# Hybrid RWKV-7 layer on eight cores: group norm's affine step moved to ScalarE, constants loaded later, last tile by halves, new orders on all engines

## The edit

Four things. In `gfin`, VectorE's two operations per head pair (times weight plus bonus, then plus bias times gate) become one ScalarE operation per head pair (times weight plus bias), one addition of the bonus over 512 columns and one multiplication by the gate over 512 columns. The bf16 constants CB are loaded in two parts: the identity ahead of tile 1, the rest behind input block 6, with the gate's LoRA weight, the pool weight and its scale; their first users wait for the new semaphores, and VectorE's copy GLO moves from `wl` 0 to `wl` 1. The last of the 17 final norms is done in two halves of 512 columns, with two stores. The lists of all engines are rewritten; their kinds and counts stay but for `gfin` on ScalarE.

```diff
         def sync_program(sp):
             sp.dma_start(out=pcol[:], in_=pcol_d[:, :]).then_inc(d_par.sem, 16)
-            for ti in range(2):
-                sp.dma_start(out=xin[ti][:, :], in_=x_d[ti * 128:(ti + 1) * 128, :]).then_inc(d_xin[ti].sem, 16)
-            sp.dma_start(out=CB[:, :], in_=cst_d[:, :]).then_inc(d_cst.sem, 16)
+            sp.dma_start(out=xin[0][:, :], in_=x_d[0:128, :]).then_inc(d_xin[0].sem, 16)
+            sp.dma_start(out=identb, in_=cst_d[:, 0:128]).then_inc(d_cst.sem, 16)
+            sp.dma_start(out=xin[1][:, :], in_=x_d[128:256, :]).then_inc(d_xin[1].sem, 16)
             for b, c0 in enumerate(BLOCKS):
...
                 if b == 0:
                     sp.dma_start(out=stgp3[1][:, :], in_=lora12_d[:, :]).then_inc(d_stp[1].sem, 16)
-                    for k, dst in enumerate((identf, honesf, restart)):
-                        sp.dma_start(out=dst[:], in_=cstf_d[...]).then_inc(d_cf.sem, 16)
                 elif b == 1:
+                    sp.dma_start(out=honesf[:], in_=cstf_d[:, 128:256]).then_inc(d_cf.sem, 16)
+                    sp.dma_start(out=restart[:], in_=cstf_d[:, 256:256 + ST]).then_inc(d_cf.sem, 16)
+                elif b == 6:
+                    sp.dma_start(out=CB[:, 128:], in_=cst_d[:, 128:]).then_inc(d_csr.sem, 16)
                     sp.dma_start(out=stgp3[2][:, :], in_=glora_d[:, :]).then_inc(d_stp[2].sem, 16)
-                elif b == 3:
                     sp.dma_start(out=psrow[:], ...)
                     sp.dma_start(out=stgp3[0][:, :]...)
-                elif b == 6:
+                elif b == 8:
                     sp.dma_start(out=X1s[0:NS, :], in_=xs_d[:, :]).then_inc(d_xs.sem, 16)
+                    sp.dma_start(out=identf[:], in_=cstf_d[:, 0:128]).then_inc(d_idf.sem, 16)
...
                 elif kind == "gfin":                      # VectorE
                     pb = h4(PS[B.bank(p)][:, :])
-                    dve.wait_ge(*DVE_VAR.at(i, "t1"))
+                    dve.wait_ge(*DVE_CB.at(i, "cb"))
+                    dve.tensor_tensor(out=T1[:], in0=T1[:], in1=Cb[i % 2][:], op=ALU.add)._wait_ge(*ACT_FIN.at(i, "a3")).then_inc(DVE_FIN.sem, 1)
                     if i >= 2:
                         dve.wait_ge(*PE_OUT.at(i - 2, "o1"))
-                    for hp in range(4):
-                        dve.scalar_tensor_tensor(out=T1[:, hp, :], in0=T1[:, hp, :], scalar=LNG8(hp), in1=Cb[i % 2][:, hp, :], op0=ALU.mult, op1=ALU.add)...
-                        if hp == 0:
-                            dve.wait_ge(*PE_GATE.at(i, "g"))
-                        dve.scalar_tensor_tensor(out=mixT[i % 2][:, hp, :], in0=T1[:, hp, :], scalar=LNBc(hp), in1=pb[:, hp, :], op0=ALU.add, op1=ALU.mult)...
+                    dve.wait_ge(*PE_GATE.at(i, "g"))
+                    dve.tensor_tensor(out=mixT[i % 2][:], in0=T1[:], in1=pb, op=ALU.mult)._wait_ge(*DVE_FIN.at(i, "s")).then_inc(DVE_FIN.sem, 1)
...
+                elif kind == "gfin":                      # ScalarE
+                    for hp in range(4):
+                        act.activation(out=T1[:, hp, :], in_=T1[:, hp, :], func=AF.Identity, scale=LNG8(hp), bias=LNBc(hp))._wait_ge(*DVE_VAR.at(i, "t1")).then_inc(ACT_FIN.sem, 1)
...
+                    if i == NTILE:                        # ScalarE, y
+                        act.activation(out=xb16[i % 2][:, 0:512], in_=X1[t][:, 0:512], func=AF.Square, scale=1.0 / 32, accum_out=rsd[:, 0:1])...
+                        act.activation(out=yrs[:, t:t + 1], in_=rsd[:, 0:1], func=AF.Identity, bias=epsc[:, 2:3])...
+                        act.activation(out=xb16[i % 2][:, 512:], in_=X1[t][:, 512:], func=AF.Square, scale=1.0 / 32, accum_out=yssq[:, t:t + 1])...
+                        act.wait_ge(*ACT_YL.at(0, "e0"))
+                        act.activation(out=yrs[:, t:t + 1], in_=yssq[:, t:t + 1], func=AF.Ln, bias=yrs[:, t:t + 1])...
...
+                    if i == NTILE:                        # VectorE, y
+                        dve.scalar_tensor_tensor(out=xa[:, 0:512], in0=xa[:, 0:512], scalar=yrs[:, t:t + 1], in1=GF[:, 0:512], op0=ALU.mult, op1=ALU.mult)...
+                        dve.scalar_tensor_tensor(out=xa[:, 512:], in0=xa[:, 512:], scalar=yrs[:, t:t + 1], in1=GF[:, 512:], op0=ALU.mult, op1=ALU.mult)...
...
         RUN = {                                           # the start of VectorE's list; all five are new
             "DVE": """
-                wi wl norm*2 wi ts lora wi ts wi ts cum ts wl ts wi ts cum ts wi ts pre wi ts*2 pre ts wi ts s_norm wi ts cum ts cum pre wo pre neu wo amat wo norm tr norm ts lora ts neu s_tr s_pool
+                norm*2 wi ts*2 wl wi lora wi ts wi ts*2 wi cum ts*2 wi cum ts pre ts*2 wi cum wi pre ts*2 wi ts s_norm ts wl wo cum wo pre*2 amat gbn norm*2 wo ts*2 s_tr s_z neu*2 lora ts tr ts neu
...
```

More of the change, by code:

```diff
@@ L421, in build_program @@
         PE_VAR = steps("pe_var", ["v"]); ACT_VAR = steps("act_var", ["ln", "rs"]); DVE_VAR = steps("dve_var", ["t1"])
-        PE_GATE = steps("pe_gate", ["g"]); DVE_FIN = steps("dve_fin", [f"{k}{hp}" for hp in range(4) for k in "sg"])
+        PE_GATE = steps("pe_gate", ["g"]); ACT_FIN = steps("act_fin", [f"a{hp}" for hp in range(4)]); DVE_FIN = steps("dve_fin", ["s", "g3"])
         PE_OUT = steps("pe_out", ["o0", "o1"]); DVE_OUT = steps("dve_out", ["o0", "o1"]); ACT_OUT = steps("act_out", ["sq"])
@@ new lines, in build_program @@
+                gfin band neu sig*2 out sig neu kk ts*2 x neu gvar ts*2 neu ts*2 kk sa amat ts neu m ts tr ts x neu gfin ts kk neu sa mixp gbn m out norm*2 gbn neu ts neu kk gvar ts*2 u x neu amat sa
+                ts tr m neu sig gfin x neu sig u sa neu sig*2 out ts neu m neu kk ts*3 gvar ts*2 tr kk band amat x neu*2 ts gbn neu sa neu gfin m x ts neu sa kk ts neu out kk m neu mixp gvar norm ts x
+                amat u norm s_pmix tr ts neu sa ts m u gfin ts neu gbn x sig ts neu sig*3 sa neu kk neu m ts out x gvar neu ts*2 tr band amat mixp ts kk sa gbn neu ts*2 neu ts m gfin kk neu x ts*2 out
@@ new lines, in build_program @@
+                neu sa norm ts norm neu m u kk gvar ts u ts neu tr x gbn ts amat sa sig neu m sig neu gfin x band ts sa neu m sig*2 neu out kk ts neu ts neu x gvar ts sa ts*3 kk amat gbn ts neu m ts
+                tr x ts neu ts sa gfin kk m mixp neu norm x neu out norm kk gvar ts neu ts u neu ts sa amat ts gfin neu m tr x u sa neu m neu sig*2 neu band sig out sig neu gbn ts kk ts amat ts gvar
+                neu x neu ts tr ts kk sa ts*2 neu ts m kk gfin ts x neu sa mixp ts out m neu gbn norm*2 x neu kk gvar ts u amat ts neu ts gbn sa tr m ts gfin neu x sa neu ts u ts neu m sig neu sig*2
@@ new lines, in build_program @@
+                out kk neu band ts neu sig ts x amat sa kk gvar neu s_yT ts gfin tr m ts neu out kk x neu ts*4 sa neu m mixp plt neu kk s_out neu x amat gvar gbn neu sa gfin gbn neu m neu x neu out
+                neu h2 sa tr m neu gvar h2 tr x amat h2 sa h2 gfin neu m x neu sa gbn up neu m out x neu gvar h2 neu up h2 neu gbn up gfin h2 sa up*2 m up x ups h2*2 sa up m up gvar out up gfin up fin
+                out dn*2 h2 dn*2 up h2 up dns up*2 h2*2 up*2 dn h2 dn*2 up h2 dn up*3 h2 up h2 up*3 dn up dn up dn up*2 dn up*5 dn up*2 dn*3 up*5 dn up dn up dn*2 ups up*7 dn*2 up dn up*3 dn up*3 dn
@@ L478, in build_program @@
+                up dn up dn up*2 dn up*6 dn up dn*3 up*7 dn*2 up dn up*2 dn up*4 dn up dn up ups dn*2 up*5 dns up dn*2 up*3 dn up dn up dns up*4 dn*2 ups up*2 dn up dn up*3 dns dn up dn up*2 dn*2 up*5
+                dn up*2 dn*2 xs dn up*7 dn*2 up dn*2 up*6 dn*4
             """,
             "DVE": """
-                wi wl norm*2 wi ts lora wi ts wi ts cum ts wl ts wi ts cum ts wi ts pre wi ts*2 pre ts wi ts s_norm wi ts cum ts cum pre wo pre neu wo amat wo norm tr norm ts lora ts neu s_tr s_pool
@@ new lines, in build_program @@
+                s_pool neu wo ts cum neu wo ts neu cum ts*2 pre ts neu wo tr s_bh ts pre m amat ts cum ts gbn s_kk pre ts neu norm ts neu s_st1 norm cum neu m ts gvar wo neu pre neu tr lora ts m amat
+                s_st2 wo ts*2 neu gfin neu m neu cum s_st1 out neu s_st2 neu ts*2 pre ts neu ts cum gvar ts neu ts amat pre m ts cum tr ts*2 neu gfin ts neu gbn cum pre out norm*2 gbn neu m neu ts
+                s_st1 gvar pre ts neu amat tr neu ts lora m ts neu gfin neu s_st2 out neu ts cum m neu ts*3 pre cum ts*2 tr gvar amat neu*2 s_st1 gbn neu pre m ts neu gfin cum neu ts cum pre ts out
@@ new lines, in build_program @@
+                neu m pre neu norm amat ts gvar norm tr s_pmix s_st2 ts*2 lora m neu gfin ts neu gbn ts neu s_st1 neu cum neu s_st2 m ts out pre neu*2 tr ts cum ts amat gvar ts cum gbn pre neu ts*3 m
+                gfin pre ts s_st1 neu ts out neu cum norm neu ts norm s_st2 pre m ts neu tr lora ts gvar gbn amat m neu ts gfin neu s_st1 cum ts neu s_st2 m out neu ts neu cum neu ts pre ts gvar ts*3
```

(56 more changed lines are left out.)

63 lines of the change are left out of this document (13 added, 50 removed).

## The computation

```python
h = rmsnorm(x, norm1_g);  proj = h @ w_in                  # 1024 -> 512 (pool) + 1792 (rwkv)
pool_out = pool_mixer(proj[..., :512])                      # trailing means of 2/4/8/16, per-group map
# rwkv: token shift, lora gates, decay, then per head, step by step:
S = S * w_t + (S @ aa_t) bb_t + v_t k_t;   y_t = S @ r_t
mu, var = mean(y), mean((y - mu)**2)                        # group norm, per head
y = ((y - mu) * rsqrt(var + GN_EPS)).reshape(B, T, 512) * ln_x_g + ln_x_b
y = (y + sum(r * k * r_k) * v) * g
x = x + concat(pool_out, y) @ w_out
x = x + square(relu(rmsnorm(x, norm2_g) @ w_up)) @ w_down
y_prompt = rmsnorm(x, norm_f_g)                             # and the same for the decode rows, and the states
```

## The kernel as it stood

| | |
|---|---|
| time, median of 3 runs | 997.5 us |
| the profiled execution's own time, and its span | 998.36 us, 996.8 us |
| spans of the eight cores | 988.5 to 996.8 us |
| busy over the span: TensorE, VectorE, ScalarE, GpSimd | 908.6, 634.5, 542.9, 179.4 us |
| the same from 550 to 750 us (MLP), of 200 us | 197.93, 80.64, 54.46, 0.00 us |
| the same from 0 to 50 us | 20.55, 29.90, 24.36, 9.03 us |
| granted clock 0 to 50, 50 to 100, 200 to 300 us | 0.94, 0.85, 0.98 |
| DMA share and rate 0 to 50 us | 0.90, 254 GB/s |
| VectorE 128x512 f32 from PSUM (L1260), from SBUF (L1383) | 682 ns, 777 ns |
| ScalarE 128x512 f32 from SBUF (L1512) | 630 ns |
| last tile: add, square, ln, exp, scale | 0.76, 1.16, 0.30, 0.21, 1.28 us |

### Profiler output for the unedited kernel

One profiled execution on the slowest core, in us unless ns is written; L12 is line 12 of the kernel. 1 busy time (PEld: TensorE's weight loads), 2 busy tenths in 40 slices (PEclk: granted clock), 3 DMA queues, 4 the chain that ended last, 5 costly groups with the idle time before them and its releaser, 6 DMA issues.

```text
span 996.8 us, 28729 instructions; the slowest of 8 cores (988.5 to 996.8 us)
## 1 busy us (share of the span) xinstructions
PE 908.6 (91%) x11747; PEld 534.6 (54%) x11824; DVE 634.5 (64%) x1306; ACT 542.9 (54%) x1102; POOL 179.4 (18%) x247
## 2 busy tenths in 40 slices
PE   1689898989999899998799999999999999999997
PEld 1446666566766666666564545444444445545443
DVE  2975999789989999889764454334324343333457
ACT  2668979678898878886566222311231111242345
POOL 0221535335253534233010000000000000000000
PEclk9869999999999999999999999999999999999999
DMA  9844132221133212024644852223133111110115
GB/s 256 251 158 115 50 108 66 66 90 41 42 111 108 66 45 87 6 76 135 222 153 155 254 193 67 85 64 106 56 95 104 48 38 46 62 43 1 64 66 210
DMA packets 38315, 99.94 MB, mean 100 GB/s; under 512 B 5372, under 2 KB 15514, under 8 KB 38170
## 3 DMA queue, kind: packets, MB, share of 16 engines
q1 hardware_dynamic: 38186, 98.11, 31.1%
HBM read 78.71 MB, written 19.85 MB: 99 GB/s over the span
## 4 chain that ended last, share of the span: by engine, by line
PE 64%; DVE 12%; issue 8%; ACT 8%; DMA 7%; SPq 1%; POOL 0%; DVEq 0%; ACTq 0%; POOLq 0%
PE ps L1095 21%; PE ps L1075 20%; PE ps L876 6%; PE ps L1056 3%; DMA stgm<-w_down 2%; PE ps L833 2%; DVE QB L1244 1%; DMA stgp<-g_lora_up 1%; PE ps L787 1%; PE ps L969 1%; PE ps L950 1%; PE ps L957 1%; DVE UB L1239 1%; DMA X<-x 1%; ACT L1485 1%
## 5 line engine op out<-in xcount | busy, mean ns | idle before, releaser
L1095 PE MATMUL ps<-WDN,actT 128*128 128x512 bf16 x998 | 225.2, 379 | 3.4 <-ACT WDN L1430 1.9
L1075 PE MATMUL ps<-H2T,WUP 128*128 128x512 bf16 x1001 | 226.5, 379 | 1.6 <-issue 0.5
L1532 ACT ACTIVATE rl<-ps 128x512 bf16<-128x512 f32 x128 | 74.8, 595 | 279.3 <-PE ps L1075 188.5
L1095 PEld LDWEIGHTS ps<-WDN,actT 128*128 128x128 bf16 x1024 | 99.7, 98 | 121.6 <-issue 2.4
L1075 PEld LDWEIGHTS ps<-H2T,WUP 128*128 128x128 bf16 x1024 | 99.3, 98 | 117.8 <-issue 0.3
L1299 DVE TENSOR_TENSOR actT<-rl 128x512 bf16<-128x512 bf16 x128 | 53.1, 426 | 169.7 <-PE ps L1095 107.9
L1313 DVE SCALAR_TENSOR_TENSOR X<-ps,rs,X 128x512 f32<-128x512 f32 x128 | 92.5, 747 | 84.7 <-PE ps L1095 84.7
L876 PE MATMUL ps<-hT,WIN 128*128 128x257 bf16 x896 | 122.4, 288 | 21.0 <-DVE hT L1152 9.3
L876 PEld LDWEIGHTS ps<-hT,WIN 128*128 128x128 bf16 x896 | 86.9, 102 | 44.1 <-issue 10.1
L1462 ACT ACTIVATE TMP<-ps,pder 128x256 f32<-128x256 f32 x112 | 52.8, 476 | 41.9 <-PE ps L876 41.2
L1244 DVE TENSOR_TENSOR QB<-ps,QB 128x512 bf16<-128x512 f32 x80 | 54.6, 683 | 13.5 <-PE ps L969 13.1
(11 more groups left out here) (261 smaller groups left out, 1626.0 us busy)
## 6 DMA issues: line engine op xcount, KB each, us to landing
stgm<-w_up SPq DMA_DIRECT2D x32, 512.0 KB, 4.0
stgm<-w_down SPq DMA_DIRECT2D x32, 512.0 KB, 4.1
stgw<-w_in SPq DMA_DIRECT2D x9, 1024.0 KB, 11.7
xin<-x SPq DMA_DIRECT2D x16, 512.0 KB, 5.7
xo<-x SPq DMA_DIRECT2D x16, 512.0 KB, 4.0
x<-xo SPq DMA_DIRECT2D x16, 512.0 KB, 5.0
X<-x SPq DMA_DIRECT2D x16, 512.0 KB, 5.7
y<-X SPq DMA_DIRECT2D x16, 512.0 KB, 2.7
```

The lines of the kernel that those rows point to most:

```text
L1075: o = pe.matmul(pb[:, :], lhsT=WUP[fb % 2][:, c, fc * 128:(fc + 1) * 128], rhs=H2T[g][:, c, :], start=(c == 0), stop=(c == 7))
L1095: o = pe.matmul(pb[:, :], lhsT=actT[:, fc, k * 128:(k + 1) * 128], rhs=WDN[fb % 2][:, fc, dh * 512:(dh + 1) * 512], start=(fc == 0), stop= ...
L1532: act.activation(out=rl[o % 2][:, :], in_=PS[B.bank(p)][:, :], func=AF.Relu)._wait_ge(*PE_UP.at(o, "p")).then_inc(ACT_UP.sem, 1)
```

## A guess before measuring

From about 50 to 500 us no engine alone was taken to set the pace, with the MLP behind keeping TensorE full. Terms for middle, start and end: 997.5 - 6 - 3 - 0.8 = about 988 us, range 978 to 998.

## On the chip

Run time went up by 1.0%.

The changed kernel takes 1009.2 us, median of four runs, against 997.45 us before: the ratio is 1.0103, with a 95% interval of 1.0078 to 1.0128. It is about 1% slower. The ratios leave out the runs in which the four cores of one half of the chip ran at a visibly lower clock (one of the four here, at 1117.5 us), while the medians count them, which lifts one of them by 1.7 us and the others by 0.4 us at most.

A forecast was written before the change was run, and what follows sets the result against it.

The forecast's parts named there:

- The step that failed: MLP behind the front part: it keeps TensorE full and is touched only in its orders; no term given.
- The middle: About 50 to 500 us: lighter VectorE with refitted orders gives back 1 to 2 us per 100, about 6 us.
- VectorE's cost after: Group norm per tile on VectorE: 3.0 us of small operations become two of 512 columns, 1.46 us.
- 310 ns were forecast: Group norm on ScalarE: four operations of 128 columns, 310 ns each, 1.2 us per tile, 20 us in all.
- The rival: Neumann evictions: in-order ScalarE becomes the limit and new order adds nothing, about 1004 us; slower overall given 0.13.
- The start: TensorE's first projection starts some 6 us sooner; later input blocks and ScalarE's chain take part back, 3 us remain.
- The end: Last tile: halving the square gives 0.5 us, the last store a little, 0.8 us in all.

The follow-up runs named there:

- the kernel with the mended join: Changed kernel with last three tiles' group norm on VectorE, late lists of before from 470 us, four w_up conversions one to three pieces later: 1002.25 us, ratio 1.007.

## Review

### Why the prediction was wrong

The forecast was 988 us, faster by 1%; the kernel took 1009.2 us, slower by 1%. The main cause is the new order of the engines' lists behind the front part, from about 470 us on. Put alone into the kernel before, these late lists make it 1014.6 us instead of 995.1, and raise TensorE's idle and slow-clock loss from 500 to 630 us from 3.9 to 13.2 us (and from 450 to 500 us, where the two lists are joined, from 12.1 to 15.4); in the changed kernel the loss from 500 to 630 us is 13.5 us, and with the late lists of before it falls to 5.3 and 4.3 us in two versions. The other way round the proof is weaker: with the last three tiles' group norm on VectorE the kernel took 1.012 times as long as before, and with the late lists of before added 1.006 times, since most of what comes back behind 500 us is lost at the join. It isn't one wait. On one core TensorE waits 4.0 us for additions of X, 2.7 us for an eviction of the Neumann series, 2.1 us for w_down and 1.3 us for the final state, where before it had 1.7 and 0.9 us; and after some of these pauses its granted clock is at 1.2 instead of 2.4 GHz for a while, which is 3.8 of the 13.5 us against 0.6 before. Behind the first three lies that ScalarE comes in its list to a conversion whose load is not there, with evictions behind it: it stood 2.36 us before the Neumann eviction, 2.1 us before the w_down conversion, and 17.7 us before the additions of X. In the last case the load was hardly later than before, issued at 586.4 us in the mean of the cores against 585.8, but the list before had put two more evictions ahead of the conversion, and ScalarE stood there 1.2 us at most on any core. The page PSUM — Partial Sum Buffer of the Trainium skill, section "Engine vs sequencer instructions", calls the queues of ScalarE, VectorE and GpSimd "strict FIFO"; the trace agrees, since after the 17.7 us the two xb copies and the evictions followed at once at 591 to 595 us.

**The step that failed.** The prediction said that the MLP keeps TensorE full and is touched only in its orders, and gave these orders no term. That is where 11 us of loss came in: 9.6 us from 500 to 630 us and 1.4 us from 630 us on. In the kernel before TensorE is full there only in the steady part, with 0.4 us lost from 630 to 960 us; between the two stages it depends on loads, conversions and evictions meeting in time, and five rewritten lists were a change there as large as any other.

**The middle, 6 us forecast, 4.0 us found.** TensorE's loss from 100 to 450 us fell from 28.9 to 24.9 us. The forecast was that a lighter VectorE with refitted orders gives something back, and the two together did. What each is worth alone is not shown: with group norm put back on VectorE in the new lists the kernel took 1026.4 us, 17 us more, but these lists were made for it on ScalarE. VectorE's cost after was sized well (1.46 forecast, 1.43 measured per tile). ScalarE's was not: 310 ns were forecast for an operation of 128 columns, by scaling from one of 256 that has no per-partition scale, and it took 486 ns, four of them 1.64 us and not 1.2. The Trainium skill, page ScalarE: Activation LUTs, section "What ACT_TABLE_LOAD costs", gives 186 ns + 0.833 ns per element with about 93 ns more for each per-partition pointer operand. By estimate from these figures that makes 479 ns for 128 elements with both, and the trace agrees with 486.

**The rival.** ScalarE's in-order list as the new limit was given as the way to a slower kernel, at 1004 us, if the new order added nothing. In the changed kernel the middle did not show it, as the loss there fell, so that its 1004 us lies nearer to the measured time than the forecast by chance. But the mechanism exists: group norm on ScalarE in the old lists took 1026.7 us, with 9.9 us of ScalarE waiting for VectorE's result from 100 to 450 us on one core. It was put in by hand where VectorE's operation had been, so this is no price of the move by itself.

**The start, 3 us forecast, none found.** The first projection began 6 us earlier, as forecast, but the loss up to 100 us was 43.6 us against 41.6, and 41.2 to 43.3 in the other kernels with the new start. The ninth and last block of w_in is converted from 57.0 us on in the changed kernel, from 57.3 us before (medians of the cores): the constants were moved behind block 6, but still ahead of the last two, so that all but two loads of 64 KB precede the last block as before. That this is why nothing was gained is argued and not shown. On the slowest core TensorE waits 13.5 us in the first 60 us for blocks to be converted, in five pieces, where it had waited 9.3 us behind the weight; before the longest of the five, 5.3 us, VectorE itself had stood 3.7 us for a result of ScalarE. ScalarE's wait of 16.0 us for the decode rows looked like the cause in the chain and is not: with that load issued earlier TensorE's idle time from 40 to 60 us was 9.6 us against 9.8.

**The end, 0.8 us forecast, 0.5 us found,** from 7.1 to 6.6 us behind TensorE's last result.

What stays open: no kernel here has the new front part and a late stretch as good as before. With the late lists of before the kernel stood at 1004.0 and 1002.25 us, 1.006 and 1.007 times before, since from 450 to 500 us it lost 16.8 and 21.0 us against 12.1. From 450 to 630 us these two lose 22.1 and 25.3 us, the changed kernel 25.4. In the first VectorE waited 4.5 us on one core for a load of w_up; delaying four conversions moved the wait to another place. Whether a list fitted to that seam would keep the 4 us of the middle was not shown.

### What to carry to other kernels

Where engines run fixed lists, a change of the lists is a change of its own and needs its own term, above all where two stages overlap and conversions wait for loads; a stage that is full on average says nothing about its edges. Lists and the engine an operation runs on belong together: moving the operation in either direction without refitting cost 17 to 30 us here, so test the pair. Where a conversion waits for a load, look also at when the load was issued and what released it. And an earlier start need not last: here the first projection began 6 us sooner, the last block was converted 0.3 us sooner, and nothing was gained, so look at the last load of the set too, not only at the first.

### What was not expected of the hardware

An operation of 128 columns on ScalarE with per-partition scale and bias took 486 ns, more than one of 256 columns without per-partition operands (417 ns before), and four in a row 1.64 us; four such small ones cost 2.6 times the 630 ns of one plain operation over the 512 columns. And short pauses can cost TensorE more than their length: after one of 4.03 us the next 8 matmuls took 3.59 us, as long as 16 at the full clock. At the same place in the lists the other seven cores paused 1.3 to 3.7 us; on four of them the granted clock fell too (3.2 to 3.6 us for the matmuls that follow), and on three, after pauses of 1.3, 2.7 and 3.2 us, 8 matmuls took 1.90 us. In the kernel with the mended join the granted clock was 0.78 on one core over the 50 us in which its waits lay.
